# Samples' probabilities turned among the prompt's scores; the recurrent squares summed behind the last memory values, with three first halves of the mixer's output ahead

## The chip, the cores and the metric

One core of a Trainium2 chip runs the whole program. The metric is the device time of one execution in microseconds; the figures are medians of several executions of the same program.

## The reference, cut to what is touched

Two layers of a hybrid decoder over 256 prompt tokens and 8 sample tokens (264 columns) that share weights. The change lies in two places of each layer: where the mixer's two head groups are normalised and projected, and in the cross-attention.

```python
# mixing sub-layer
y_rnn = (h * gelu(u_gate))                       # h: RG-LRU state, by a scan over the tokens
mixed = concat([rmsnorm(y_pool, out_norm_pool), rmsnorm(y_rnn, out_norm_rnn)])
x = x + mixed @ w_out
# cross-attention, 4 heads of 256, 256 memory tokens
q = rmsnorm(x, norm_mem) @ w_mq
s = einsum('bthd,bmhd->bhtm', q, k) * 256 ** -0.5
p = softmax(s)
x = x + einsum('bhtm,bmhd->bthd', p, v) @ w_mo
...
# channel mixer: dense SwiGLU in layer 0, top-2-of-8 SwiGLU experts in layer 1
```

## The kernel before, in words

Features lie on the 128 partitions and tokens in the free dimension: `x` is 8 chunks of 128 features by 264 tokens. Every large weight arrives in "units" of 128 x 1024 float32 (4 chunks of 128 input features by 256 output columns), which SP streams into an 11-slot `ring` in the order of `stream_plan`. ACT copies a unit to `wh`, rounded to float32r (line 1196), DVE subtracts to get the rest in `weight_lo` (line 1605), and PE forms each product from three matmuls, high by high, high by low and low by high (`product`; lines 683 to 685 with 264 columns and three more where the last product frees the ring's slot). A pair of output tiles (256 columns of the weight) needs two units: the first half of the input features (chunks 0 to 3) and the second (chunks 4 to 7). So one half of a pair is 24 matmuls.

ACT and DVE split units ahead of PE through a `Splitter`: `S.upto(k)` stands among their other work and splits every unit up to `k` plus 2 in the streaming order. `behind(kind, l, m, ahead, last)` gives `k` from the place of unit `(kind, l, m)` in that order, so the streaming order sets how many units are split after which output tile. `wh` holds 5 units: the split of a unit waits until the unit 5 places earlier was used by PE.

Every PSUM result is a tile of `bank_plan`, and tile number n takes bank n mod 8. `take_bank(n)` makes PE wait until tile n - 8 of the same bank was read. `project_pair` takes the banks of both its tiles at once, ahead of its first matmul.

Around the mixer's end PE runs the memory's values (`mv`, four pairs), with the pool squares' sum (`psq`) ahead of the last pair and the recurrent squares' sum (`rsq`, line 721) in the middle of that pair; then the mixer's output `out`, four pairs. The first half of an `out` pair reads the normalised pool chunks (0 to 3), the second the recurrent ones (4 to 7); they come from `scaled_parts`, in which DVE scales a chunk (line 1615), ACT rounds it (line 1218) and DVE writes the rest (line 1620), after the root and its reciprocal (lines 1209 and 1600). The halves run as: pair 0 first, pair 1 first, pair 0 second, pair 1 second, then pairs 2 and 3 whole. Behind them stand the sum of squares for the next norm (line 713), which waits for the residuals (line 1641, DVE) and squares (line 1350, ACT) of all 8 tiles, a pair of the memory's keys (`kn`), and the query projection (`mq`).

On ACT the order at this place is: recurrent squares (line 1340), the 4 pool chunks, a unit, the root of `rsq`, the 4 recurrent chunks, a unit, and then `values(l, 3)` (line 1232), which copies the last two `mv` tiles out of their banks. The four kinds of PSUM tiles stand in `bank_plan` as `psq`, `mv 3` (two tiles), `rsq`, `out` (eight tiles).

In the cross-attention the samples' scores share one tile (`scs`); their 32 rows of probabilities `prs` are turned by PE (tile `pts`, line 854), and DVE spreads them into `pz` (line 1828). The prompt's scores are four tiles `sc` (two blocks t of 128 tokens by two pairs of heads, line 844; 8 matmuls of each block make 16 rows in the trace). DVE takes their maxima (lines 1818, 1819), ACT the exponentials with sums (line 1374), DVE divides (lines 1840, 1843) and signals `p_ready` for each. PE then needs `pz` for the samples' values (`sample_values(0)`, line 866) and `p_ready` of both blocks to turn the prompt's probabilities (`pt`, line 911).

## Time and profile before

| | |
|---|---|
| three runs | 1082.15, 1086.38, 1086.81 us; median 1086.38 |
| profiled execution | 1088.62 us, span 1087.0 us |
| PE busy | 1044.2 us (96%) |
| PE weight loads busy | 983.0 us (90%) |
| DVE busy | 782.3 us (72%) |
| ACT busy | 640.8 us (59%) |
| chain that ended last | PE 73%, DVE 16%, ACT 6%, DMA 3%, issue 2% |
| mean granted TensorE clock | 0.98 |

Times in the trace are microseconds from the span's start, and a row's duration can overlap its neighbour's. PE's matmul rows are pipelined: each of the 264-column float32r matmuls shows 0.28 us, while the starts lie 0.12 us apart, so lengths of stretches are read from starts. The 256-column score matmuls are plain float32 and show two rows each. A releaser behind "<-" is what ended the idle time before an instruction.

### The profile page before, as it was taken

To read this page: it belongs to the slowest core of one execution; us is meant where nothing else is said; L and a number is where in the kernel's file an instruction comes from. 1 tells how busy PE (TensorE), PEld (TensorE's weight loads), DVE (VectorE), ACT (ScalarE), POOL (GpSimd) and SP (SyncE) were. 2 spreads that over 40 slices of the span, in tenths; PEclk is the share of its full clock that TensorE was granted. 3 is DMA by queue.
4 is the path that set the end of the run, shared out by engine and by line. 5 is a ranking of instruction groups with operands and counts; after the bars stand their busy time and mean duration, and the time that the engine had idled before them with its cause. 6 is when DMAs were issued, how large, how long until landed. Compare 5 with 4: busy or idle time off the path is not lost.

```text
span 1087.0 us, 19538 instructions
## 1 busy us (share of the span) xinstructions
PE 1044.2 (96%) x7476; PEld 983.0 (90%) x7476; DVE 782.3 (72%) x1117; ACT 640.8 (59%) x852; POOL 31.0 (3%) x52
## 2 busy tenths in 40 slices
PE   6999999999999999999999997999999999999996
PEld 5999997799999999998996896999999898989995
DVE  5697753576555556698753536999989898989984
ACT  5767533464433435467533453787767776877772
POOL 0010000000000000000000011000000000000000
PEclk8999999999999999999999986999999999999998
DMA  9554559885555655554559755999989998999881
GB/s 365 156 175 148 157 167 363 315 307 175 177 182 184 178 183 187 164 156 149 174 178 360 296 213 169 358 374 351 398 302 382 359 378 296 381 342 357 324 318 42
DMA packets 65811, 278.26 MB, mean 256 GB/s; under 512 B 7568, under 2 KB 7824, under 8 KB 65088
## 3 DMA queue, kind: packets, MB, share of 16 engines
q1 hardware_dynamic: 62352, 264.33, 69.1%
q0 software_dynamic: 2944, 12.40, 3.0%
q8 instruction: 57, 0.93, 0.3%
q10 hardware_dynamic: 432, 0.38, 0.1%
q14 instruction: 26, 0.21, 0.1%
HBM read 270.03 MB, written 7.06 MB: 255 GB/s over the span
## 4 chain that ended last, share of the span: by engine, by line
PE 73%; DVE 16%; ACT 6%; DMA 3%; issue 2%; DVEq 0%; ACTq 0%; SPq 0%
PE bank L683 9%; PE bank L684 8%; PE bank L685 8%; PE bank L686 8%; PE bank L688 7%; PE bank L687 7%; DVE weight_lo L1605 5%; PE bank L675 3%; PE bank L681 3%; PE bank L680 3%; ACT wh L1196 2%; PE bank L713 2%; PE bank L1050 2%; DMA ring<-experts 2%; DVE rstd L1600 1%
## 5 line engine op out<-in xcount | busy, mean ns | idle before, releaser
L1926 DVE TENSOR_TENSOR weight_lo<-ring,wh 128x1408 fp32r<-128x1408 f32 x192 | 306.4, 1621 | 39.3 <-ACT wh L1465 36.2
L1605 DVE TENSOR_TENSOR weight_lo<-ring,wh 128x1024 fp32r<-128x1024 f32 x170 | 205.1, 1222 | 149.8 <-ACT wh L1196 149.5
L1465 ACT ACTIVATE wh<-ring 128x1408 fp32r<-128x1408 f32 x188 | 258.5, 1380 | 60.1 <-PE bank L681 49.2
L1196 ACT ACTIVATE wh<-ring 128x1024 fp32r<-128x1024 f32 x170 | 176.6, 1055 | 132.0 <-PE bank L679 108.1
L683 PE MATMUL bank<-xh,wh 128*128 128x264 f32 x812 | 237.0, 292 | 7.1 <-DVE xl L1620 4.3
L684 PE MATMUL bank<-xl,wh 128*128 128x264 f32 x812 | 231.9, 286 | 0.0
L685 PE MATMUL bank<-xh,weight_lo 128*128 128x264 f32 x812 | 231.6, 285 | 0.0
L683 PEld LDWEIGHTS bank<-xh,wh 128*128 128x128 f32 x812 | 154.0, 190 | 16.4 <-issue 11.0
L687 PE MATMUL bank<-wh,xl 128*128 128x352 f32 (+1 forms) x496 | 168.0, 339 | 0.0
L684 PEld LDWEIGHTS bank<-xl,wh 128*128 128x128 f32 x812 | 154.3, 190 | 0.1
L685 PEld LDWEIGHTS bank<-xh,weight_lo 128*128 128x128 f32 x812 | 153.9, 190 | 0.0
L686 PE MATMUL bank<-wh,gathered_hi 128*128 128x352 f32 x384 | 126.3, 329 | 3.1 <-DVE xl L2014 1.8
L688 PE MATMUL bank<-weight_lo,gathered_hi 128*128 128x352 f32 x384 | 124.2, 324 | 0.0
L687 PEld LDWEIGHTS bank<-wh,xl 128*128 128x128 f32 x496 | 93.8, 189 | 4.1
L683 PE MATMUL bank<-hidden_hi,wh 128*128 128x264 f32 (+1 forms) x266 | 76.0, 286 | 1.3 <-DVE hidden_lo L1632 1.3
L686 PEld LDWEIGHTS bank<-wh,gathered_hi 128*128 128x128 f32 x384 | 72.7, 189 | 4.6 <-issue 2.3
L684 PE MATMUL bank<-hidden_lo,wh 128*128 128x264 f32 (+1 forms) x266 | 75.3, 283 | 0.0
L685 PE MATMUL bank<-hidden_hi,weight_lo 128*128 128x264 f32 (+1 forms) x266 | 75.1, 282 | 0.0
L688 PEld LDWEIGHTS bank<-weight_lo,gathered_hi 128*128 128x128 f32 x384 | 73.0, 190 | 0.0
L681 PE MATMUL bank<-wh,xl 128*128 128x352 f32 (+1 forms) x192 | 66.4, 346 | 0.0
L683 PEld LDWEIGHTS bank<-hidden_hi,wh 128*128 128x128 f32 x266 | 50.1, 188 | 1.7 <-issue 1.6
L684 PEld LDWEIGHTS bank<-hidden_lo,wh 128*128 128x128 f32 x266 | 50.1, 189 | 0.1
(286 smaller groups left out, 1715.0 us busy)
## 6 DMA issues: line engine op xcount, KB each, us to landing
ring<-experts SPq DMA_DIRECT2D x192, 704.0 KB, 6.0
ring<-dense SPq DMA_DIRECT2D x234, 512.0 KB, 3.7
o_k<-kv POOLq DMA_DIRECT2D x2, 1024.0 KB, 7.9
o_v<-kv POOLq DMA_DIRECT2D x2, 1024.0 KB, 10.2
x<-xT SPq DMA_DIRECT2D x2, 528.0 KB, 5.0
o_y<-sq SPq DMA_DIRECT2D x4, 264.0 KB, 2.2
gatew<-gate_w POOLq DMA_DIRECT2D x2, 512.0 KB, 11.3
mem<-memT SPq DMA_DIRECT2D x1, 1024.0 KB, 13.2
```

What stands on the lines that cost most here:

```text
L675: mm(out, s_hi, m_lo, start=start, stop=False)
L681: return mm(out, s_lo, m_hi, start=False, stop=stop)
L683: mm(out, s_hi, m_hi, start=start, stop=False)
L684: mm(out, s_hi, m_lo, start=False, stop=False)
L685: return mm(out, s_lo, m_hi, start=False, stop=stop)
L686: mm(out, s_hi, m_hi, start=start, stop=False)
L687: mm(out, s_lo, m_hi, start=False, stop=False)
L688: return mm(out, s_hi, m_lo, start=False, stop=stop)
L1196: A(high(k), raw(u), ACT.Copy).then_inc(hi_ready, 1)
L1465: A(ehigh_of(jj), eraw(jj % ESLOTS), ACT.Copy).then_inc(ehi_ready, 1)
L1605: V.tensor_tensor(low(u), raw(u), high(k).bitcast(F32), ALU.subtract).then_inc(lo_ready, 1)
L1926: V.tensor_tensor(elow_of(jj % ESLOTS), eraw(jj % ESLOTS), ehigh_of(jj).bitcast(F32), ALU.subtract).then_inc(elo_ready, 1)
```

## The change

Three edits, the same in both layers.

1. PE sums the recurrent squares (`rsq`) after the second half of the last `mv` pair, not before it.
2. Of the mixer's output, the first halves of three pairs stand ahead of the first second half, in place of two. The streaming order of the units follows (`MIXED_FIRST`): the second unit of pair 0 is fourth in place of third, that of pair 1 fifth in place of fourth.
3. The turn of the samples' probabilities (`pts`) stands between the prompt's first and second block of scores in PE's order and in the bank plan, and DVE's spreading into `pz` follows the first block's maxima in place of the second's.

```diff
--- before.py
+++ after.py
@@ -109,6 +109,7 @@
 
 
 HALVES_FIRST = (0, 2, 1, 3, 4, 5, 6, 7)
+MIXED_FIRST = (0, 2, 4, 1, 3, 5, 6, 7)
 
 
 def stream_plan():
@@ -128,7 +129,7 @@
             elif kind == "mo":
                 out.extend((kind, l, i) for i in HALVES_FIRST[2:])
             elif kind == "out":
-                out.extend((kind, l, i) for i in HALVES_FIRST)
+                out.extend((kind, l, i) for i in MIXED_FIRST)
             else:
                 add(kind, l, n)
             if kind == "mq":
@@ -173,8 +174,9 @@
         out += [("mq", l, m) for m in range(4)]
         out += [("scs", l)]
         out += [("mq", l, m) for m in range(4, KC)]
-        out += [("sc", l, t, hp) for t in range(2) for hp in range(2)]
+        out += [("sc", l, 0, hp) for hp in range(2)]
         out += [("pts", l)]
+        out += [("sc", l, 1, hp) for hp in range(2)]
         out += [("pvs", l, 0)]
         out += [("pt", l, h) for h in range(NH)]
         out += [("pv", l, h) for h in range(2)]
@@ -797,13 +799,11 @@
                                 full(i, nn[mc])
                             elif mc:
                                 i.then_inc(unit_used, 1)
-                        if s == 3 and half == 0:
-                            mixer_sum("rsq", l, rsq_ready, RC)
+                mixer_sum("rsq", l, rsq_ready, RC)
                 for half in range(2):
-                    for s in range(2):
+                    for s in range(3):
                         project_pair("out", l, s, xhi, xlo, T, mixed_ready if s == 0 else None, KC * l, halves=(half,))
-                for s in range(2, 4):
-                    project_pair("out", l, s, xhi, xlo, T)
+                project_pair("out", l, 3, xhi, xlo, T)
                 norm_sum(("ssq", 3 * l + 1), 3 * l + 1)
                 project_pair("kn", l, 0, mhi, mlo, NM)
 
@@ -834,7 +834,8 @@
                 for m in range(KC):
                     wait_read(pe, tiles[key_tile(l, m)])
                     wait_read(pe, tiles[("mq", l, m)])
-                for t in range(2):
+                def prompt_scores(t):
+
                     for hp in range(2):
                         n = tiles[("sc", l, t, hp)]
                         b = take_bank(n)
@@ -847,12 +848,14 @@
                                     frees(i, ("kc", l, 15))
                         full(i, n)
 
+                prompt_scores(0)
                 n = tiles[("pts", l)]
                 b = take_bank(n)
                 pe.wait_ge(p_ready, 5 * l + 1)
                 for mc in range(MC):
                     i = nc.tensor.transpose(b[:, mc * P:(mc + 1) * P], prs[:, mc * P:(mc + 1) * P], ident)
                 full(i, n)
+                prompt_scores(1)
 
                 def sample_values(h):
 
@@ -1817,7 +1820,7 @@
                         wait_full(dve, n)
                         link(V.tensor_reduce(mx[:, j:j + 2], bank(n)[:, :].rearrange("p (h m) -> p h m", h=2), AX_X, ALU.max))
                         V.tensor_scalar(nmx[:, j:j + 2], mx[:, j:j + 2], -(HD ** -0.5), None, ALU.mult).then_inc(max_ready, 1)
-                    if t:
+                    if t == 0:
                         n = tiles[("pts", l)]
                         wait_full(dve, n)
                         for mc in range(MC):
```

PE, the last `mv` pair and the mixer's output in layer 0, first matmul of each piece with what it waits for; `wh,hidden_hi` is the memory's values, `sq,ones` the sum `rsq`, and the rest are the halves of `out`, whose tiles 0 to 7 lie in banks 2 to 7, 0 and 1. Before:

```order
L721 MATMUL bank1<-sq,ones 128x264 [waits y_rnn_squares_ready,bank_read1]
...
L686 MATMUL bank7<-wh,hidden_hi 128x256 [waits weight_lo_ready]
...
L683 MATMUL bank2<-xh,wh 128x264 [waits weight_lo_ready,mixed_ready,bank_read3,bank_read2]
...
L683 MATMUL bank4<-xh,wh 128x264 [waits weight_lo_ready,bank_read5,bank_read4]
...
L683 MATMUL bank2<-xh,wh 128x264 [waits mixed_ready,weight_lo_ready]
...
L683 MATMUL bank4<-xh,wh 128x264 [waits weight_lo_ready]
...
L683 MATMUL bank6<-xh,wh 128x264 [waits weight_lo_ready,bank_read7,bank_read6]
...
L683 MATMUL bank0<-xh,wh 128x264 [waits weight_lo_ready,bank_read1,bank_read0]
```

And now (lines are 2 to 3 further down):

```order
L688 MATMUL bank7<-wh,hidden_hi 128x256 [waits weight_lo_ready]
...
L723 MATMUL bank1<-sq,ones 128x264 [waits y_rnn_squares_ready,bank_read1]
...
L685 MATMUL bank2<-xh,wh 128x264 [waits weight_lo_ready,mixed_ready,bank_read3,bank_read2]
...
L685 MATMUL bank4<-xh,wh 128x264 [waits weight_lo_ready,bank_read5,bank_read4]
...
L685 MATMUL bank6<-xh,wh 128x264 [waits weight_lo_ready,bank_read7,bank_read6]
...
L685 MATMUL bank2<-xh,wh 128x264 [waits mixed_ready,weight_lo_ready]
...
L685 MATMUL bank4<-xh,wh 128x264 [waits weight_lo_ready]
...
L685 MATMUL bank0<-xh,wh 128x264 [waits weight_lo_ready,bank_read1,bank_read0]
```

The sum stands behind the values, and the first half of pair 2, which waits for the readers of banks 6 and 7, now stands ahead of both second halves; before it was behind them.

DVE, the residuals of the same projection: `weight_lo` rows are units split ahead, `x` rows the residuals of the tiles. Before:

```order
L1605 TENSOR_TENSOR weight_lo<-ring,wh 128x1024 [waits weight_hi_ready] x3
L1641 TENSOR_TENSOR x<-bank4,x 128x264 [waits bank_full4]
L1641 TENSOR_TENSOR x<-bank5,x 128x264 [waits bank_full5]
L1605 TENSOR_TENSOR weight_lo<-ring,wh 128x1024 [waits weight_hi_ready]
L1641 TENSOR_TENSOR x<-bank6,x 128x264 [waits bank_full6]
L1641 TENSOR_TENSOR x<-bank7,x 128x264 [waits bank_full7]
L1605 TENSOR_TENSOR weight_lo<-ring,wh 128x1024 [waits weight_hi_ready] x2
L1641 TENSOR_TENSOR x<-bank0,x 128x264 [waits bank_full0]
L1641 TENSOR_TENSOR x<-bank1,x 128x264 [waits bank_full1]
L1605 TENSOR_TENSOR weight_lo<-ring,wh 128x1024 [waits weight_hi_ready]
L1600 RECIPROCAL rstd<-rms 128x264 [waits bank_read2]
```

And now:

```order
L1608 TENSOR_TENSOR weight_lo<-ring,wh 128x1024 [waits weight_hi_ready] x4
L1644 TENSOR_TENSOR x<-bank4,x 128x264 [waits bank_full4]
L1644 TENSOR_TENSOR x<-bank5,x 128x264 [waits bank_full5]
L1608 TENSOR_TENSOR weight_lo<-ring,wh 128x1024 [waits weight_hi_ready]
L1644 TENSOR_TENSOR x<-bank6,x 128x264 [waits bank_full6]
L1644 TENSOR_TENSOR x<-bank7,x 128x264 [waits bank_full7]
L1608 TENSOR_TENSOR weight_lo<-ring,wh 128x1024 [waits weight_hi_ready]
L1644 TENSOR_TENSOR x<-bank0,x 128x264 [waits bank_full0]
L1644 TENSOR_TENSOR x<-bank1,x 128x264 [waits bank_full1]
L1608 TENSOR_TENSOR weight_lo<-ring,wh 128x1024 [waits weight_hi_ready]
L1603 RECIPROCAL rstd<-rms 128x264 [waits bank_read2]
```

One unit moved from behind the third pair of residuals (banks 6 and 7) to behind the first pair (ahead of banks 4 and 5).

DVE, the prompt's softmax in layer 0, first row of each piece; `TENSOR_REDUCE` are maxima, `COPY` the spreading into `pz`, `RECIPROCAL` the start of a division. Before:

```order
L1818 TENSOR_REDUCE small<-bank7 128x2 [waits bank_full7]
L1819 TENSOR_SCALAR small<-small 128x2 [waits dve_chain]
L1840 RECIPROCAL small<-small 128x2 [waits bank_read6,exp_half_done]
...
L1840 RECIPROCAL small<-small 128x2 [waits dve_chain,bank_read7,exp_half_done]
...
L1818 TENSOR_REDUCE small<-bank0 128x2 [waits dve_chain,bank_full0]
...
L1818 TENSOR_REDUCE small<-bank1 128x2 [waits bank_full1]
...
L1828 COPY work<-bank2 128x4x4x2 [waits bank_full2]
L1828 COPY work<-bank2 128x4x4x2
L1840 RECIPROCAL small<-small 128x2 [waits dve_chain,bank_read2,bank_read0,exp_half_done]
...
L1840 RECIPROCAL small<-small 128x2 [waits dve_chain,bank_read1,exp_half_done]
```

And now:

```order
L1821 TENSOR_REDUCE small<-bank7 128x2 [waits bank_full7]
L1822 TENSOR_SCALAR small<-small 128x2 [waits dve_chain]
L1831 COPY work<-bank0 128x4x4x2 [waits bank_full0]
L1831 COPY work<-bank0 128x4x4x2
L1843 RECIPROCAL small<-small 128x2 [waits dve_chain,bank_read0,bank_read6,exp_half_done]
...
L1843 RECIPROCAL small<-small 128x2 [waits dve_chain,bank_read7,exp_half_done]
...
L1821 TENSOR_REDUCE small<-bank1 128x2 [waits dve_chain,bank_full1]
...
L1821 TENSOR_REDUCE small<-bank2 128x2 [waits bank_full2]
...
L1843 RECIPROCAL small<-small 128x2 [waits bank_read1,exp_half_done]
...
L1843 RECIPROCAL small<-small 128x2 [waits dve_chain,bank_read2,exp_half_done]
```

The two copies stand behind the first block's maxima and ahead of all divisions; before they were behind the second block's maxima. PE turns the samples' probabilities (the source of the copies) behind 8 score matmuls in place of 16.

## Rows read from the trace of the kernel before

**Rows 1.** The page, part 1, busy time of each engine over the span.
```profile
PE 1044.2 (96%) x7476; PEld 983.0 (90%) x7476; DVE 782.3 (72%) x1117; ACT 640.8 (59%) x852; POOL 31.0 (3%) x52
```

**Rows 2.** Timeline, PE, layer 0: start us, us, instruction, [idle before <-releaser].
```profile
105.45 2.02 PE L721 MATMUL bank<-sq,ones 128*128 128x264 f32 x8 [0.44 <-ACT sq L1340]
...
111.29 0.39 PE L683 MATMUL bank<-xh,wh 128*128 128x264 f32 x1
...
113.22 0.29 PE L683 MATMUL bank<-xh,wh 128*128 128x264 f32 x1
...
116.00 0.28 PE L679 MATMUL bank<-xl,wh 128*128 128x264 f32 x1
...
118.74 0.28 PE L683 MATMUL bank<-xh,wh 128*128 128x264 f32 x1
```

**Rows 3.** Timeline, DVE, layer 0, same stretch and on to the next norm.
```profile
110.23 1.01 DVE L1620 TENSOR_TENSOR xl<-sq,xh 128x264 fp32r<-128x264 f32 x2
...
117.21 1.01 DVE L1620 TENSOR_TENSOR xl<-sq,xh 128x264 fp32r<-128x264 f32 x2
...
123.57 3.50 DVE L1605 TENSOR_TENSOR weight_lo<-ring,wh 128x1024 fp32r<-128x1024 f32 x3 [1.44 <-ACT wh L1196]
...
134.82 0.77 DVE L1641 TENSOR_TENSOR x<-bank,x 128x264 f32<-128x264 f32 x2
137.02 1.23 DVE L1605 TENSOR_TENSOR weight_lo<-ring,wh 128x1024 fp32r<-128x1024 f32 x1 [1.43 <-ACT wh L1196]
139.03 1.80 DVE L1600 RECIPROCAL rstd<-rms 128x264 f32<-128x264 f32 x1 [0.79 <-ACT rms L1209]
```

**Rows 4.** Timeline, ACT, layer 0, same stretch.
```profile
104.88 1.36 ACT L1340 ACTIVATE sq<-work 128x264 f32<-128x264 f32 x4 [2.20 <-DVE work L1784]
...
118.61 0.64 ACT L1232 ACTIVATE kv<-bank 128x256 f32<-128x256 f32 x2
...
135.94 1.04 ACT L1196 ACTIVATE wh<-ring 128x1024 fp32r<-128x1024 f32 x1
138.52 0.48 ACT L1209 ACTIVATE rms<-bank,eps 128x264 f32<-128x264 f32 x1 [1.53 <-PE bank L713]
```

**Rows 5.** Timeline, PE, layer 0: next norm's sum, last late chunk of the queries.
```profile
134.76 3.72 PE L713 MATMUL bank<-sq,ones 128*128 128x264 f32 x16
...
148.99 0.39 PE L683 MATMUL bank<-xh,wh 128*128 128x264 f32 x1
```

**Rows 6.** Timeline, PE, layer 0, from the prompt's scores to the sample's values.
```profile
177.34 7.17 PE L844 MATMUL bank<-kv,sq 128*128 128x256 f32 x32
184.35 0.38 PE L854 MATMUL bank<-con,work 128*128 128x128 f32 x2
186.14 1.91 PE L866 MATMUL bank<-ring,work 128*2 128x256 f32 x32 [1.40 <-DVEq L1582]
...
189.88 1.91 PE L866 MATMUL bank<-ring,work 128*2 128x256 f32 x32
```

**Rows 7.** Timeline, DVE, layer 0, the softmax beside those scores.
```profile
178.95 0.35 DVE L1811 TENSOR_SCALAR work<-work,small 128x256 f32<-128x256 f32 x1
...
181.83 0.17 DVE L1819 TENSOR_SCALAR small<-small 128x2 f32<-128x2 f32 x1
...
185.72 0.30 DVE L1828 COPY work<-bank 128x32 f32<-128x32 f32 x2
...
187.49 0.62 DVE L1843 TENSOR_SCALAR work<-work,small 128x256 f32<-128x256 f32 x2
```

**Rows 8.** Waits of PE, layer 1, 500 to 640 us: total, times, longest.
```profile
PE bank L721 <- ACT sq L1340: 2.2, 1, 2.2
PE bank L866 <- DVEq L1582: 1.4, 1, 1.4
```

**Rows 9.** Windows: busy of PE, PEld, DVE, ACT, POOL, then granted clock, DMA share, GB/s.
```profile
509.00:511.00 2.00, 0.01 (x1) 0.00 (x0) 1.66 (x3) 0.35 (x2) 0.88 (x3) 1.00 0.60 96
630.00:634.00 4.00, 4.00 (x23) 3.61 (x23) 0.00 (x0) 1.78 (x3) 1.09 (x2) 0.57 0.12 49
```


## The prediction

> **What bounds the kernel now.** I read the page's busy times first: PE is busy 1044.2 of 1087.0 us [rows 1], so a change of order can only win from PE's idle time or lose by adding to it. Next come PE's timeline and waits at the places that the change touches. At the mixer's end of layer 0 PE is idle 0.44 us ahead of the recurrent sum at 105.45, because ACT's four squares run from 104.88 [rows 2, 4]. PE next loses time inside the first pair's second half. Matmuls start 0.121 us apart (23 steps from 113.22 to 116.00), so a product of three takes 0.36 us and half a pair (24) 2.90 us. The first half of pair 1 ends at 116.12. The four products behind it should take 1.45 us and last until 118.74, 2.62 us: 1.17 us are spent waiting for recurrent chunks, whose last low part DVE finishes at 117.21 + 1.01 = 118.22 [rows 2, 3]. In the attention PE waits 1.40 us for `pz`, until 186.14 [rows 6]. Layer 1 has the same picture, with 2.2 us in place of 0.44 ahead of the sum, and 1.4 us for `pz` [rows 8].
>
> **The recurrent sum behind the values.** The same 8 matmul rows are issued, so the edit costs no PE work. The sum ends about 2.9 us later, but nobody needs it sooner: ACT takes its root only behind the pool chunks, after 111.2, and its new end is near 109.6 (105.0, where the values' first half ends, + 2.9 for their second half + 1.7 for the sum, whose rows last 2.02 with the overlap of the ends). Its wait disappears, and so does the gain. PE would reach the fourth pool chunk at 109.6 + 3 x 0.36 = 110.7, but DVE finishes that chunk at 110.23 + 1.01 = 111.24 whatever PE does. PE's matmul on it starts at 111.29 before [rows 2, 3], and again now. The 0.44 us becomes a wait one step further on. The same holds in layer 1: the 2.2 us moves behind the sum, where the same normalisation is late. I cost the edit at 0; if its cover (the pool chunks' lateness) were gone, 0.6 us in layer 0 would come free.
>
> **A third first half ahead.** Now the half of pair 2 should fill the wait for the recurrent chunks: 2.90 us of work cover the 2.62 - 1.45 us, a gain of 1.17 us per layer. But this half opens tiles 4 and 5, in banks 6 and 7. `project_pair` takes both banks ahead of its first matmul, and the bank plan gives bank 7 last to the first tile of `mv 3`. ACT copies this tile out in `values(l, 3)`, which starts at 118.61 [rows 4], behind the recurrent chunks and a unit; nothing in the diff moves it. Of two copies in 0.64 us the first is over near 118.95. So PE, in order, stands from 116.12 until 119.0: 2.9 us. Everything queued behind it on PE is late, both second halves among them. Against 1.17 us of waiting before, this is +1.75 us: PE ends the projection at 119.0 + 144 x 0.121 = 136.4, where before it was 116.12 + 1.17 + 17.4 = 134.7. The trace of before does not show this wait. Its lower bound is 0 (the bank is free in time, gain -1.17), its upper one the whole 2.9 us; I take the upper, as both ends are in rows and the copy's place on ACT is fixed.
>
> The Trainium skill (Perfetto Trace Analysis, Optimizing Tensor Performance, Matmuls) says that independent groups should rotate through the banks, so that the evacuation of one overlaps the matmuls of the next. The kernel does rotate; by this rule the half would run without a wait, and the sum of this part would be -1.17 us per layer; the row of the copy at 118.61 speaks against it.
>
> **The units split ahead.** Unit (out, 1) now has place 3 and (out, 3) place 4. So DVE splits four units behind the first pair of residuals, not three, and one not two behind the third. Low parts follow each other by 1.14 us (three in 3.50 with an overlap). The first residual pair now waits for PE's tiles 0 and 1, full near 125.0 (119.0 + two halves). A unit follows 2.20 us behind a pair's start (134.82 to 137.02), or 1.9 behind its second residual, so its four units start near 126.9 and end at 131.4. Each next step, residual pair to unit to residual pair, takes 2.20 + 1.14 us [rows 3]. With one unit in each gap, pairs 2, 3 and 4 start at 131.4, 134.8 and 138.1, the last 3.3 us later than before (134.82). ACT's high part followed its start by 1.12 us (135.94), and the squares lie between, so they are ready at 139.2, just ahead of PE's eighth sum matmul at 136.5 + 7 x 0.42 = 139.4 (eight in 3.72 us, the last end overlapping) [rows 5]. So the sum is not delayed, but the unit behind that pair is: its high part goes at 139.2, its low part from 140.3 to 141.45. Only then can DVE take the reciprocal, which before began at 139.03 [rows 3, 4], right after the root. The root, which PE's later sum puts 1.75 us back, would be ready at 140.8, so this adds 0.65 us. The reciprocal is 2.4 us late in all. PE hides none of that: before, it waited for chunks 4 to 7 in the query projection until 148.99 [rows 5], and they hang on the reciprocal. Cost of the two edits together: +2.4 us per layer, with bounds of -1.17 and 2.9.
>
> **The turn of the samples' probabilities.** They are divided by 178.95 + 0.35 = 179.3, and the first block ends at 177.34 + 16 x 0.22 = 180.9, so the turn waits for nothing. DVE can copy from about 182.0 (behind its maxima at 181.83), for 0.30 us, and `pz` is ready near 182.3, long before the scores end near 184.7. PE's 1.40 us for `pz` vanishes, and the samples' values run from 184.7 to 186.6. The next wait takes part of it: turning the prompt's probabilities needs both blocks' divisions. The copies now delay the first block's divisions by 0.4 us, of which 0.1 to 0.15 remain, since DVE waited for ACT there. So the last division, 187.49 + 0.62 = 188.11 before, is ready near 188.25 [rows 6, 7]. Of 16 turns 10 need only the first three divisions, then two wait until 188.35 and four follow. The end is near 189.05, where before it was 189.85. That is -0.8 us per layer, with bounds of 0 and -1.44. The loads that the samples' values set free go out earlier by as much.
>
> **The sum.** +2.4 - 0.8 = +1.6 us per layer, +3.2 us for both. Nothing behind absorbs it: the norm, the query projection and the ring's loads all start from PE. The profiled execution, 1088.62 us (span 1087.0 and 1.6 around it), becomes 1091.8. It lies 2.2 us above the median of the three runs; 1086.38 + 3.2 = 1089.6 us. About 0.5% (5.4 us) is what a measurement of this kernel can tell from no change, so the forecast is a small loss that hardly shows.
>
> **Rivals.**
> - The bank costs its 1.75 us but the reciprocal is not later than PE, or `pz` gives up to its 1.44 us. Then each layer costs +0.3 to +1.0 us, the total is +0.6 to +1.9 us, 1087.0 to 1088.3. For it: the DVE estimate rests on six steps in a row. Against: each step has a row. Chance 0.2.
> - The edits work as meant, with neither bank nor divisions in the way: -(1.17 + 1.40) x 2 = -5.1 us, 1081.2. For it: both idle times are there. Against: the copy at 118.61. Chance 0.07.
> - The clock. A stretch of 2.9 us in which PE does nothing drops the granted clock to 1.2 GHz behind it. Against: layer 1's 2.2 us of idleness left it at 1.00. For it: from 630 to 634 it was 0.57, behind narrow router matmuls, a loss of 4 x 0.43 = 1.7 us [rows 9]. It decides from the point at which the stall at bank 7 is long enough; at one such drop per layer, 3.2 + 3.4 = +6.6 us, 1093.0: slower. Chance 0.15. The Trainium skill (Perfetto Trace Analysis, Matmul Optimizations) says that the engine scales its power with utilization, so matmuls should run back to back; that speaks for this rival, and the row of layer 1's idle time does not yet bear it out.
>
> **How the numbers follow.** The forecast gets 0.53, the rivals 0.2, 0.07 and 0.15, and 0.05 is left for what I haven't seen. The range reaches from the first rival (1087.0), less the 2.5 us by which medians of few runs may differ, to the clock's 1093.0 plus 1: 1084.5 to 1094. Faster by over 0.5% needs the second rival and some scatter: 0.05. Slower by over 0.5% takes most of the clock's 0.15, and a little of the forecast and the rest: 0.18. The rest, 0.77, is within 0.5%.
>
> **What would show it.** In the profile after, the sum at line 723 has no wait for the squares, but the products on the pool chunks behind it do. The first matmul of the third first half starts near 119.0 with some 2.9 us idle before it, released by ACT's copy at line 1235, and PE's next matmuls have no gaps. Four low parts stand in a row at 126.9, and the reciprocal starts at 141.4, directly behind a low part. In the attention the samples' values have no wait, and the turns of the prompt's probabilities have one of 0.5 to 0.7 us. I am wrong if that half starts at 116.1, if the clock falls behind the stall, or if the query projection's last chunk comes less than 2 us later than 148.99.

## The result, and the profile after

| | before | after |
|---|---|---|
| median of 12 executions | 1086.53 us | 1090.45 us |
| lowest and highest | 1082.15, 1088.55 us | 1088.41, 1094.88 us |
| profiled execution, span | 1088.62, 1087.0 us | 1089.88, 1088.2 us |

The ratio is 1.0049, with a 95% interval of 1.0033 to 1.0064: slower by 0.3 to 0.6%. The medians lie 3.9 us apart; the ratio compares the means (1086.30 and 1091.58 us), which lie 5.3 us apart. The executions after the change stand in two groups, 1088.4 to 1090.8 (seven) and 1093.6 to 1094.9 us (five), and the mean granted clock of a whole execution is 0.980 to 0.983 in the first and 0.977 to 0.980 in the second.

PE's share, busy time from the page of the kernel after, where [rows 1] stood before:

```profile
PE 1041.8 (96%) x7476; PEld 978.8 (90%) x7476; DVE 782.8 (72%) x1117; ACT 641.1 (59%) x852; POOL 31.0 (3%) x52
```

PE is busy 2.4 us less in a span 1.2 us longer. Its timeline in layer 0 after the change, with the wait ahead of an instruction in brackets, answers to [rows 2]:

```profile
106.72 1.94 PE L723 MATMUL bank<-sq,ones 128*128 128x264 f32 x8
...
110.31 0.39 PE L685 MATMUL bank<-xh,wh 128*128 128x264 f32 x1
...
118.10 0.36 PE L685 MATMUL bank<-xh,wh 128*128 128x264 f32 x1 [2.80 <-issue]
```

The recurrent sum at 106.72 has no wait any more, and the third first half (the first half of pair 2, at 118.10) has one of 2.80 us. The trace names no releaser for it ("issue"). ACT in the same stretch [rows 4] has the bank's reader at that time:

```profile
103.92 1.37 ACT L1343 ACTIVATE sq<-work 128x264 f32<-128x264 f32 x4 [2.21 <-DVE work L1787]
...
117.63 0.64 ACT L1235 ACTIVATE kv<-bank 128x256 f32<-128x256 f32 x2
...
139.44 0.48 ACT L1212 ACTIVATE rms<-bank,eps 128x264 f32<-128x264 f32 x1
```

The copies of the values (line 1235) start at 117.63, and PE goes on 0.47 us later, when the first of the two is over. DVE behind it, up to the next reciprocal, answers to [rows 3]:

```profile
122.73 0.43 DVE L1644 TENSOR_TENSOR x<-bank,x 128x264 f32<-128x264 f32 x1 [2.25 <-PE bank L687]
124.19 0.43 DVE L1644 TENSOR_TENSOR x<-bank,x 128x264 f32<-128x264 f32 x1 [1.03 <-PE bank L681]
126.07 4.63 DVE L1608 TENSOR_TENSOR weight_lo<-ring,wh 128x1024 fp32r<-128x1024 f32 x4 [1.44 <-ACT wh L1199]
130.62 0.77 DVE L1644 TENSOR_TENSOR x<-bank,x 128x264 f32<-128x264 f32 x2
132.82 1.23 DVE L1608 TENSOR_TENSOR weight_lo<-ring,wh 128x1024 fp32r<-128x1024 f32 x1 [1.44 <-ACT wh L1199]
133.97 0.77 DVE L1644 TENSOR_TENSOR x<-bank,x 128x264 f32<-128x264 f32 x2
136.17 1.23 DVE L1608 TENSOR_TENSOR weight_lo<-ring,wh 128x1024 fp32r<-128x1024 f32 x1 [1.44 <-ACT wh L1199]
137.31 0.77 DVE L1644 TENSOR_TENSOR x<-bank,x 128x264 f32<-128x264 f32 x2
139.51 1.23 DVE L1608 TENSOR_TENSOR weight_lo<-ring,wh 128x1024 fp32r<-128x1024 f32 x1 [1.44 <-ACT wh L1199]
140.66 1.79 DVE L1603 RECIPROCAL rstd<-rms 128x264 f32<-128x264 f32 x1
```

DVE waits 2.25 and 1.03 us for PE's first two tiles, then does four units, three pairs of residuals and three more units, with a wait of 1.44 us for ACT's high part ahead of each group of units, and the reciprocal stands directly behind a unit. All of this trace lies 0.97 us earlier than that of before, and the difference arises before 20 us, where PE's clock was low for 3.4 us in place of 6.8. So I read distances from the start of ACT's four recurrent squares. To the reciprocal it is 140.66 - 103.92 = 36.74 us, where it was 139.03 - 104.88 = 34.15: 2.6 us more. In layer 1 it is 550.01 - 511.73 = 38.28, where it was 34.13. The rows of layer 1, first before the change, then after:

```profile
510.65 1.36 ACT L1340 ACTIVATE sq<-work 128x264 f32<-128x264 f32 x4 [3.98 <-DVE work L1784]
...
544.78 1.80 DVE L1600 RECIPROCAL rstd<-rms 128x264 f32<-128x264 f32 x1 [0.77 <-ACT rms L1209]
```

```profile
511.73 1.37 ACT L1343 ACTIVATE sq<-work 128x264 f32<-128x264 f32 x4 [3.97 <-DVE work L1787]
...
550.01 1.80 DVE L1603 RECIPROCAL rstd<-rms 128x264 f32<-128x264 f32 x1
```

PE's timeline there, and the windows around its stall:

```profile
516.14 0.36 PE L685 MATMUL bank<-xh,wh 128*128 128x264 f32 x1 [1.42 <-DVE xl L1623]
...
525.90 0.53 PE L685 MATMUL bank<-xh,wh 128*128 128x264 f32 x1 [2.79 <-issue]
```

```profile
519.00:522.00 3.00, 3.00 (x27) 3.00 (x27) 2.96 (x4) 0.00 (x0) 0.00 (x0) 1.00 0.30 68
...
526.00:529.00 3.00, 3.00 (x14) 3.00 (x15) 2.01 (x2) 1.02 (x2) 1.38 (x2) 0.50 0.01 5
```

From 519 to 522 PE is full at 1.00. Behind the wait of 2.79 us the granted clock falls to 0.50 (1.2 GHz) for some 3.5 us of full work; the row of the third first half's first matmul is 0.53 us long there and 0.36 in layer 0. That is the 1.5 us by which layer 1 is later than layer 0 at the reciprocal.

PE's timeline in layer 0's attention answers to [rows 6]:

```profile
178.92 3.72 PE L845 MATMUL bank<-kv,sq 128*128 128x256 f32 x16
182.48 0.38 PE L856 MATMUL bank<-con,work 128*128 128x128 f32 x2
182.70 3.62 PE L845 MATMUL bank<-kv,sq 128*128 128x256 f32 x16
186.25 1.91 PE L869 MATMUL bank<-ring,work 128*2 128x256 f32 x32
188.09 0.44 PE L914 MATMUL bank<-con,work 128*128 128x128 f32 x2
189.01 1.92 PE L914 MATMUL bank<-con,work 128*128 128x128 f32 x14 [0.48 <-DVEq L1585]
190.97 1.91 PE L869 MATMUL bank<-ring,work 128*2 128x256 f32 x32
192.80 3.72 PE L883 MATMUL bank<-work,kv 128*128 128x256 f32 x16
```

The last row is the prompt's values, which before the change stood here:

```profile
191.72 3.72 PE L880 MATMUL bank<-work,kv 128*128 128x256 f32 x16
```

No wait stands ahead of the samples' values (186.25), and one of 0.48 us ahead of the third turn of the prompt's probabilities (189.01). DVE beside it [rows 7]:

```profile
183.49 0.30 DVE L1831 COPY work<-bank 128x32 f32<-128x32 f32 x2
...
188.28 0.62 DVE L1846 TENSOR_SCALAR work<-work,small 128x256 f32<-128x256 f32 x2
...
189.32 0.62 DVE L1846 TENSOR_SCALAR work<-work,small 128x256 f32<-128x256 f32 x2
```

The third division (188.28) ends at 188.90, and the third turn follows it. From the first score matmul to the prompt's values it is 192.80 - 178.92 = 13.88 us, before 191.72 - 177.34 = 14.38: 0.50 us less, and 13.86 us in layer 1.

The two places cost +2.04 us in layer 0 (72.46 to 75.00 us from squares to scores, less 0.50) and +3.2 us in layer 1 (72.50 to 76.22, less 0.5). The profiled executions differ by 1.3 us only, because the other periods at 1.2 GHz do not fall in the same places in both: 1.0 us is won near the start, and the kernel before alone has one at 671 to 675 us and one at 1071 to 1074 us, together some 3 us.

### The profile page after: what moved, and what is told of

It reads as the page before. It is cut to its first block, busy times and chain, and to the rows that moved or that the text cites. A ratio compares the mean times of both kernels' runs of the same rounds, so it can differ in the third digit from the quotient of the medians.

```text
span 1088.2 us, 19538 instructions
## 1 busy us (share of the span) xinstructions
PE 1041.8 (96%) x7476; PEld 978.8 (90%) x7476; DVE 782.8 (72%) x1117; ACT 641.1 (59%) x852; POOL 31.0 (3%) x52
## 4 chain that ended last, share of the span: by engine, by line
PE 70%; DVE 17%; ACT 6%; issue 3%; DMA 3%; DVEq 0%; ACTq 0%; SPq 0%
PE bank L685 9%; PE bank L686 8%; PE bank L687 8%; PE bank L688 8%; PE bank L690 7%; PE bank L689 7%; DVE weight_lo L1608 6%; PE bank L677 3%; ACT wh L1199 3%; PE bank L683 3%; PE bank L682 3%; DMA ring<-experts 2%; PE bank L1053 1%; PE bank L883 1%; PE bank L819 1%
## 5 line engine op out<-in xcount | busy, mean ns | idle before, releaser
L1929 DVE TENSOR_TENSOR weight_lo<-ring,wh 128x1408 fp32r<-128x1408 f32 x192 | 306.3, 1621 | 37.7 <-ACT wh L1468 34.6
```

The costliest lines, as they stand in the source:

```text
L1929: V.tensor_tensor(elow_of(jj % ESLOTS), eraw(jj % ESLOTS), ehigh_of(jj).bitcast(F32), ALU.subtract).then_inc(elo_ready, 1)
```

## The experiments

Each ran against the kernel before, and each is described below the table. "Third half" is short for the third first half. "Distance" is from the start of the recurrent squares to the reciprocal of the next norm. A (c) marks a layer whose profile shows the clock at 0.50 in between.

| kernel | wait ahead of the third half | distance, layers 0 and 1 | median, before | ratio, 95% interval |
|---|---|---|---|---|
| before | none | 34.15, 34.13 | | |
| after | 2.8 | 36.74, 38.28 (c) | 1090.45, 1086.53 | 1.0049, 1.0033 to 1.0064 |
| e_bank | none | 33.72, 33.70 | 1083.75, 1085.43 | 0.9986, 0.9969 to 1.0004 |
| e_units | 2.8 | 39.48 (c), 36.73 | 1093.39, 1085.43 | 1.0077, 1.0049 to 1.0105 |
| e_turn_only | none | 34.13, 34.15 | 1084.32, 1085.43 | 0.9996, 0.9978 to 1.0013 |
| e_mixer_only | 2.8 | 38.27 (c), 38.30 (c) | 1094.31, 1085.43 | 1.0078, 1.0058 to 1.0099 |
| e_take | 1.3 | 35.26, 35.26 | 1090.42, 1085.58 | 1.0040, 1.0025 to 1.0055 |
| e_take_again | 1.3 | 35.26, 35.25 | 1087.11, 1086.17 | 1.0017, 1.0000 to 1.0033 |
| e_late | 3.7 | 39.23 (c), 39.04 (c) | 1096.82, 1085.58 | 1.0101, 1.0088 to 1.0114 |
| e_sum_back | 2.8 | 39.49 (c), 38.29 (c) | 1094.77, 1085.58 | 1.0071, 1.0049 to 1.0092 |
| e_sum_only | none | 34.14, 34.28 (c) | 1088.40, 1086.17 | 1.0011, 0.9993 to 1.0028 |
| e_early | none | 32.99, 33.01 | 1084.00, 1085.58 | 0.9978, 0.9962 to 0.9994 |
| e_best2 | none | 33.00, 32.99 | 1083.66, 1086.17 | 0.9981, 0.9962 to 1.0000 |

**The bank.** The copy of the values goes up on ACT, into the time in which ACT waits for DVE:

```diff
                 root(tiles[("rsq", l)], T, 2.0 / D)
+                values(l, 3)
                 high_parts(RC, KC)
                 S.upto(start("out", l) + 3)
-                values(l, 3)
```

> The changed kernel, but ACT copies the last two tiles of the memory's values out of their banks right behind the root of the recurrent sum, ahead of the recurrent chunks instead of behind them. Theory (bank 7 holds the third first half back): the 2.8 us idle time of PE ahead of that half is gone in both layers, the recurrent chunks do not wait, and the granted clock stays at 1.00 around 520 to 530 us. From the start of ACT's recurrent squares to the reciprocal of the next norm it takes about 33.6 us in layer 0, where it was 34.15 before the change and 36.74 with it. Time against the kernel before: -2 us (-0.2%), with no group of executions 4 us slower. Rival (the half waits for its weights or for something else): PE still idles over 2 us there, and the time stays at +4 us.

ACT, and the next reciprocal on DVE, in layer 0:

```profile
103.71 1.37 ACT L1343 ACTIVATE sq<-work 128x264 f32<-128x264 f32 x4 [2.23 <-DVE work L1787]
...
110.80 0.65 ACT L1235 ACTIVATE kv<-bank 128x256 f32<-128x256 f32 x2
```

```profile
137.43 1.79 DVE L1603 RECIPROCAL rstd<-rms 128x264 f32<-128x264 f32 x1
```

The copies run at 110.80, behind the root, and PE waits nowhere longer than 0.12 us from 104 to 137 us, neither at the third half nor for the recurrent chunks. Its work runs through, and the clock stays at 1.00 in that stretch. The distance is 33.72 us against 33.6 expected. The time fell to 0.9986 of that before, where the change had taken it to 1.0049; the interval, 0.9969 to 1.0004, includes no change and excludes the loss. So the wait is for the reader of bank 7, and it and what it draws along are the whole loss. The rival is out.

The second test of the bank leaves ACT alone, and PE takes bank 7 only ahead of the second tile:

```diff
-                bb = [take_bank(n) if 0 in halves else bank(n) for n in nn]
+                bb = [take_bank(n) if 0 in halves and (key, s, u) != ("out", 2, 1) else bank(n) for u, n in enumerate(nn)]
...
                     for u in range(2):
+                        if (key, s, half, u) == ("out", 2, 0, 1):
+                            take_bank(nn[u])
```

> The changed kernel, but PE takes bank 7 only ahead of the second tile's matmuls of the third first half, not together with bank 6 ahead of the first tile's. Theory (bank 7 alone holds the half back): 12 matmuls (1.45 us) run right behind the second first half, and PE then idles about 1.4 us instead of 2.8. From the recurrent squares to the reciprocal 35.3 us in both layers where it was 36.7 with the stall and the full clock. If the clock falls because of the length of the stall, no stretch at 1.2 GHz lies behind the shorter one, and the time is +1 us against the kernel before; rival (the clock falls for all the idle time around the place, the waits on the pool chunks too): it still falls in layer 1, and the time is +2.5 us or more.

PE in layer 0:

```profile
118.83 0.39 PE L685 MATMUL bank<-xh,wh 128*128 128x264 f32 x1 [1.29 <-ACT kv L1237]
```

The releaser is now named, ACT's copy. Wait and distance (1.29, 35.26) are as expected, and the clock stayed near the stall in both layers. The time, +4.3 us at the ratio's 1.0040, is far over the +1 expected. So the same kernel ran again.

> e_take once more, since its trace had the shorter way to the reciprocal and no fall of the clock near the stall, yet its executions took +4.3 us in place of +1. Theory (what is over is the clock elsewhere, in the router's stretch around 630 to 680 us, and differs between executions): the trace again shows a stall of 1.3 us, 35.3 us from the squares to the reciprocal and no stretch at 1.2 GHz between 115 and 130 or 520 and 535 us; time times mean granted clock lies again 1 to 1.5 us above that of the kernel before. Rival (the clock also falls behind stalls of 1.3 us): a stretch at 1.2 GHz shows there in this profile.

The trace repeated itself to 0.01 us, the clock again stayed at that place, and the time was now +1.8 us (1.0017). Neither run shows the clock falling behind the 1.3 us. But both show it low elsewhere, here in a stretch of layer 1 where the kernel before had none, 575 to 578 us, behind a wait of PE that is 2.38 us here and 1.16 us in the kernel before:

```profile
574.86 3.56 PE L821 MATMUL bank<-ring,work 128*32 128x256 f32 x32 [2.38 <-DVEq L1587]
```

**The units split ahead.** The count of units behind the first pair of residuals goes back to three:

```diff
-                        S.upto(behind("out", l, m, 5, start("kn", l) + 3))
+                        S.upto(behind("out", l, m, 4 if m < 4 else 5, start("kn", l) + 3))
...
-                        S.upto(behind(key, l, m, ahead, last))
+                        S.upto(behind(key, l, m, ahead - (key == "out" and m < 4), last))
```

> The changed kernel with the units split ahead as before the change: three behind the first pair of residuals, one behind the second, two behind the third. Theory as predicted (the unit moved ahead makes the reciprocal late): the reciprocal comes 0.6 to 1.1 us earlier than in the changed kernel, 35.6 to 36.1 us behind the start of the recurrent squares, and the time is about +2.5 us against the kernel before. Rival (the same six units and three pairs of residuals stand between the first pair and the last either way, and what is late is the first pair, which waits for PE): the reciprocal stays at 36.7 us, and the time at +4 us.

DVE in layer 1, where the clock stayed:

```profile
535.82 0.43 DVE L1644 TENSOR_TENSOR x<-bank,x 128x264 f32<-128x264 f32 x1 [1.03 <-PE bank L681]
537.69 3.50 DVE L1608 TENSOR_TENSOR weight_lo<-ring,wh 128x1024 fp32r<-128x1024 f32 x3 [1.44 <-ACT wh L1199]
...
546.66 2.36 DVE L1608 TENSOR_TENSOR weight_lo<-ring,wh 128x1024 fp32r<-128x1024 f32 x2 [1.44 <-ACT wh L1199]
...
552.28 1.80 DVE L1603 RECIPROCAL rstd<-rms 128x264 f32<-128x264 f32 x1
```

Three units stand in the first gap and two in the last, and the reciprocal comes at 36.73 us, as in the changed kernel (36.74). The moved unit costs nothing: my theory falls, and the rival holds. Six units and three pairs stand behind the first pair either way, and the chain starts when PE has filled the second tile of that pair. From DVE's residual of this tile to the reciprocal it takes 16.46 us in e_units (535.82 to 552.28) and within 0.02 us as much in the changed kernel (124.19 to 140.66), in e_bank and in both runs of e_take. What differs is the start. Before the change it was 121.71, the second of these two:

```profile
121.37 0.76 DVE L1641 TENSOR_TENSOR x<-bank,x 128x264 f32<-128x264 f32 x2
```

That is 16.83 us behind the squares, and after the change it is 20.28, 3.45 us later. The reciprocal is only 2.6 us later, because before the change DVE was through early and waited 0.79 us for the root [rows 3]. Whether that can be used was tried on top of e_bank:

```diff
-                S.upto(start("out", l) + 4)
+                S.upto(start("out", l) + 6)
                 for m in range(KC):
                     wait_read(act, tiles[("out", l, m)])
...
-                S.upto(start("out", l) + 4)
+                S.upto(start("out", l) + 6)

                 residual("out", l, 5, start("kn", l) + 3)
```

> The changed kernel with the copies of the values behind the root of the recurrent sum (no stall at bank 7), and two more units split ahead of the first pair of residuals, so two fewer behind it. Theory (the reciprocal is late because the first residuals start late and six units stand between them and the last): DVE has four units ahead of the residuals, two behind the first pair, and the reciprocal comes 32.8 us behind the recurrent squares, where it was 34.15 before the change and 33.7 with the bank free. Time -3.5 us against the kernel before. Rival (PE, not the chain of residuals, bounds the reciprocal once the bank is free): 33.7 us again, and -2 us.

DVE in layer 0:

```profile
117.99 4.63 DVE L1608 TENSOR_TENSOR weight_lo<-ring,wh 128x1024 fp32r<-128x1024 f32 x4 [0.52 <-ACT wh L1199]
122.54 0.76 DVE L1644 TENSOR_TENSOR x<-bank,x 128x264 f32<-128x264 f32 x2
124.74 2.36 DVE L1608 TENSOR_TENSOR weight_lo<-ring,wh 128x1024 fp32r<-128x1024 f32 x2 [1.44 <-ACT wh L1199]
...
137.13 1.80 DVE L1603 RECIPROCAL rstd<-rms 128x264 f32<-128x264 f32 x1
```

Four units now fill the time in which DVE had waited, two stand behind the first pair, and the distance is 33.0 us, 0.7 less than in e_bank. At the scores 0.4 us of it is left in layer 0. The time is 0.9978 of that before, the lowest of all kernels here, though its interval overlaps that of e_bank.

**The parts alone.** Without the mixer's part:

```diff
-MIXED_FIRST = (0, 2, 4, 1, 3, 5, 6, 7)
+MIXED_FIRST = (0, 2, 1, 3, 4, 5, 6, 7)
...
+                        if s == 3 and half == 0:
+                            mixer_sum("rsq", l, rsq_ready, RC)
-                mixer_sum("rsq", l, rsq_ready, RC)
                 for half in range(2):
-                    for s in range(3):
+                    for s in range(2):
...
-                project_pair("out", l, 3, xhi, xlo, T)
+                for s in range(2, 4):
+                    project_pair("out", l, s, xhi, xlo, T)
```

> The kernel before with the turn of the samples' probabilities among the prompt's scores, and nothing of the mixer's part. Theory: PE's wait of 1.40 us for pz is replaced by one of about 0.5 us ahead of the third turn of the prompt's probabilities; from the first score matmul to the first matmul of the prompt's values it takes 13.9 us where it was 14.4, in both layers. Time against the kernel before: -1.0 us (-0.1%). Rival (the whole wait comes back elsewhere in the attention): 0. Rival (the whole 1.4 us is won per layer): -2.8 us.

PE in layer 0, from the samples' values:

```profile
184.25 1.91 PE L871 MATMUL bank<-ring,work 128*2 128x256 f32 x32
...
187.00 1.91 PE L916 MATMUL bank<-con,work 128*128 128x128 f32 x14 [0.47 <-DVEq L1587]
```

The wait of 1.40 us is one of 0.47, and scores to values take 13.87 us in layer 0 and 13.76 in layer 1: 0.5 to 0.6 us won per layer. The whole time's interval includes no change, so the clock time alone would not have shown it. The other part alone, with `prompt_scores(1)` and the spreading back in their old places and the bank plan with them:

> The changed kernel with the turn of the samples' probabilities put back behind all prompt's scores: only the mixer's part is left. Theory: from the start of the recurrent squares to the first score matmul it takes 75.0 us in layer 0 (72.5 before the change), 2.5 us more, and as much or, with the clock at 1.2 GHz behind the stall, 4.2 us more in layer 1. Time against the kernel before: +5 to +6 us, about 1 us more than the changed kernel's. Rival (the mixer's part costs only the 1.6 us by which the stall exceeds the old waits): +3.3 us.

It cost more than either theory gave, +8.5 us at the ratio 1.0078. The window behind the stall in layer 0, as before busy times, clock, DMA and GB/s:

```profile
118.00:123.00 5.00, 5.00 (x31) 5.00 (x30) 1.75 (x2) 0.76 (x1) 1.12 (x2) 0.66 0.00 0
```

The 5 us behind the stall have a clock of 0.66 with PE full, 1.7 us lost. It is so in both layers: 38.3 us in place of 36.7.

The sum alone:

```diff
-                        if s == 3 and half == 0:
-                            mixer_sum("rsq", l, rsq_ready, RC)
+                mixer_sum("rsq", l, rsq_ready, RC)
```

> The kernel before with only the recurrent sum moved behind the last pair of the memory's values. Theory (the wait moves from the sum to the pool chunks and nothing is won): no wait ahead of the sum in either layer, a wait on the pool chunks of 0.5 us in layer 0 and about 2 us in layer 1, and the reciprocal 34.15 us behind the recurrent squares in both, as before. Time 0 within 1 us. Rival (the wait ahead of the sum is won): -2.6 us.

PE in layer 1:

```profile
512.92 1.94 PE L722 MATMUL bank<-sq,ones 128*128 128x264 f32 x8
516.30 0.36 PE L684 MATMUL bank<-xh,wh 128*128 128x264 f32 x1 [1.44 <-DVE xl L1623]
...
517.71 0.59 PE L684 MATMUL bank<-xh,wh 128*128 128x264 f32 x1
```

The sum (512.92) has no wait, and the pool chunks behind it have one of 1.44 us and smaller ones. The distance is unchanged in layer 0. In layer 1 it is 34.28, with the clock at 0.50 from 517.7 to 521.1, most of which hides behind the recurrent chunks' own wait. The ratio's interval, 0.9993 to 1.0028, includes no change and excludes the rival's -2.6 us. And the opposite, the changed kernel with only the sum back between the halves:

> The changed kernel with the recurrent sum put back between the halves of the last pair of the memory's values; the third first half and the turn stay. Theory (moving the sum only moves a wait, from ahead of the sum to the pool chunks): from the recurrent squares to the reciprocal 36.7 us as in the changed kernel where the clock stays, time about +4 us. In layer 1 the 2.2 us of idle time stand further ahead of the stall again; if the clock's fall hangs on both together, it falls less often, and the time is nearer +3 us. Rival (the move of the sum wins 0.4 us in layer 0 and 2.2 us in layer 1): +6.5 us.

The time, +7.7 us by the ratio, fits the rival's number but not its mechanism. The stalls are 2.8 us as before, and the wait of 2.2 us is back ahead of the sum without a gain behind it; what is longer are two stretches at 0.50, of 7 us in layer 0 and 3.5 in layer 1. The executions spread from 1088.55 to 1099.52 us. I take nothing from it on the sum beyond what e_sum_only shows.

**A longer stall.** The copy of the values goes one unit further down:

```diff
                 S.upto(start("out", l) + 3)
-                values(l, 3)
                 S.upto(start("out", l) + 4)
+                values(l, 3)
```

> The changed kernel with the copy of the values one more unit later on ACT: the stall of PE ahead of the third first half is 3.8 us instead of 2.8. Theory: the reciprocal is 1 us later, 37.7 us behind the recurrent squares where the clock stays, and the granted clock falls to 1.2 GHz behind the stall in both layers of the profiled execution, for 3 to 7 us; time +9 us against the kernel before (1 us and some 1.5 to 2 us of clock per layer more than the changed kernel). Rival (the clock's fall has nothing to do with the stall): the clock stays at 1.00 there, and the time is +6 us.

PE in layer 0:

```profile
119.57 0.36 PE L685 MATMUL bank<-xh,wh 128*128 128x264 f32 x1 [3.74 <-issue]
```

The stall is 3.7 us, the clock fell behind it in both layers, and the distances of 39.23 and 39.04 are the 37.7 expected plus 1.5 and 1.3 for the clock. The time rose to 1.0101.

**Both places mended.** e_early, with DVE's order in the attention changed as well:

```diff
+                maxima(0, 0)
+                maxima(0, 1)
+                spread()
+                divided(0, 0)
+                maxima(1, 0)
+                divided(0, 1)
+                maxima(1, 1)
+                divided(1, 0)
+                divided(1, 1)
```

> e_early, and in the attention DVE takes the maxima of the second block's first pair of heads between the two divisions of the first block, and those of the second pair behind them. Theory (the turns wait for the second block's divisions, which start late because DVE does both divisions of the first block ahead of the second block's maxima): PE's wait ahead of the third turn shrinks from 0.48 us to 0.3 us or less, and from the first score matmul to the first matmul of the prompt's values it takes 13.5 to 13.7 us instead of 13.8. Time times mean granted clock 0.3 to 0.6 us below e_early's; time -4 us against the kernel before. Rival (ACT's exponentials bound the last division): the wait stays at 0.48 us.

PE's turns in layer 1:

```profile
590.94 1.50 PE L914 MATMUL bank<-con,work 128*128 128x128 f32 x10
592.59 0.87 PE L914 MATMUL bank<-con,work 128*128 128x128 f32 x6 [0.15 <-DVEq L1585]
```

The wait is 0.15 us, and scores to values take 13.57 and 13.58 us. The step is real in the trace (0.3 us per layer), and too small for the times: 0.9981 here and 0.9978 for e_early can't be told apart.

**The clock, all profiles together.** Ten layers of the profiles have a stall of 2.8 us or more ahead of the third half (after, e_units, e_mixer_only, e_sum_back, e_late). In eight of them the clock fell to 0.50 behind it. Sixteen layers (before, e_bank, e_take, e_take_again, e_turn_only, e_early, e_best2, e_sum_only) have none so long there, and it fell in one, e_sum_only's second. To see what is left without the clock I multiply each execution's time with its mean granted clock and average. It is rough, because low clock in a wait costs nothing. It gives 1067.3 to 1068.2 us for the kernel before in the three groups of experiments, 1069.8 after the change, 1072.4 for e_mixer_only, 1073.8 for e_late, 1070.6 for e_units, 1070.8 for e_sum_back, 1069.5 and 1069.2 for the two runs of e_take, 1067.5 for e_sum_only, 1065.9 for e_turn_only, 1064.8 for e_bank, 1064.5 for e_early and 1064.0 for e_best2. The standard error of each is 0.2 to 0.5 us. For e_mixer_only this gives +5.1 us, which is twice the 2.55 us that the changed kernel's layer 0 loses from squares to scores at the full clock. For the changed kernel it gives +1.6 to +2.6 us where the traces' distances give 4.1, and no run shows why.

## Why the prediction was right, and where its steps failed

- **Sign and size.** Forecast was +3.2 us, 1089.6 us; measured was +3.9 us between the medians, 1090.45 us, inside the range. It is within 0.5% by a hair, and the interval reaches past it. That the size fits so well is in part luck: the median lies in the lower of the two groups, while the means differ by 5.3 us, and the forecast holds nothing for the clock.
- **The sum behind the values, costed at 0.** Right: the matmul on the fourth pool chunk starts at 110.31 in layer 0, which with the 0.97 us of the whole trace is 111.28, and it was forecast at 111.29. In layer 1 the wait of 2.2 us stands behind the sum now, 1.42 us of it in one piece (516.14). In e_sum_only the reciprocal of layer 0 is where it was, 34.14 us behind the squares.
- **The third half and bank 7.** Right, and the main cause: 2.80 us idle where 2.9 was forecast, given by ACT's copy. e_bank takes it away and the loss with it; e_take halves it and 1.5 us of distance go; e_late lengthens it.
- **The units split ahead.** The forecast of the reciprocal was good: 2.4 us late, measured 2.6. So were its two terms, 1.75 us for the root and 0.65 from the root to the reciprocal: in layer 0 the root is over at 139.44 + 0.48 = 139.92, 1.9 us later than before against the squares, and the reciprocal starts 0.74 us behind it. But that "four units behind the first pair of residuals, not three, and one not two behind the third" is no cause. e_units puts the unit back and nothing moves. What the sum needed was the late first pair of residuals and the fixed 16.46 us of DVE behind it. My lower bound, -1.17 us with the bank free, overlooked that too: with the third half ahead of the second halves the second tile is added 17.26 us behind the squares in e_bank, where it was 16.83, and e_bank's reciprocal comes only 0.43 us earlier than before the change.
- **The samples' turn.** The mechanism was right, but "-0.8 us per layer" was mis-sized: it is -0.50. I took the last division to be 0.14 us late. The scores start at 178.92 where they did at 177.34, 1.58 us later; the last division ends at 189.32 + 0.62 = 189.94, against 188.11 + 1.58 = 189.69, which makes it 0.25 us late. That is 0.11 of the missing 0.3 us. The rest is behind it: from the eleventh turn to the samples' second values I took 0.70 us, and it is 0.92 (190.05 to 190.97). I also took the third division as ready, and PE waited 0.48 us for it, ahead of the third turn. e_best2 shows that DVE's order was a limit: with it changed the wait stands ahead of the eleventh turn, and it takes 13.57 us, where 14.38 - 0.8 = 13.58 was forecast. (The upper bound of 1.44 us for a wait of 1.40 was a slip.)
- **The sum of the terms.** Forecast were 2.4 - 0.8 = +1.6 us per layer. The traces give 2.54 - 0.50 = +2.04 in layer 0: the mixer's term 0.14 too small, the turn's gain 0.3 too large. Layer 1 adds 1.2 us for the clock. At the query projection's last late chunk layer 0 is 2.6 us late (150.61 + 0.97, where it was 148.99). So both layers' distances without the clock's part give 4.1 us. How much the clock adds or returns in either kernel, and so how the +3.9 us of the medians or the +5.3 of the means divide, is not shown.
- **The clock.** I gave it 0.15, and argued from layer 1's 2.2 us of idle time at 1.00. That step failed, and by my own sign ("if the clock falls behind the stall") the forecast was wrong there: one row without a fall is no bound, as the fall behind a stall differs between executions. It came in eight of ten layers, and costs 1.3 to 2.8 us each time. It may be why there are two groups of times, and why kernels with the stall of 2.8 us or more lie at 1.005 to 1.010. That is argued, as one execution of each was profiled, and the executions of the kernel before, without the stall, spread over 8 us too (1082.06 to 1090.12). The rival's price of +3.4 us for two falls was fair: two falls of 3.4 us cost 3.1 in e_mixer_only. The rule cited with it (the Trainium skill, Perfetto Trace Analysis, Matmul Optimizations), that matmuls should run back to back because the engine scales its power with utilization, is borne out by these runs in direction.
- **The rule of rotating banks** (the Trainium skill, Perfetto Trace Analysis, Optimizing Tensor Performance, Matmuls) did not save the third half: rotation by eight was kept, and the stall was 2.8 us, because the copy that frees bank 7 stood behind the recurrent chunks and a unit in ACT's queue (117.63). With the copy moved (e_bank, at 110.80) the half runs without a wait, and the rule holds.

What stays open: what exactly makes the clock fall. Longer waits go with it, but it fell in e_sum_only behind waits of which the longest was 1.44 us, and not behind 1.29 us plus 1.4 us in e_take. The waits of e_sum_only, on the pool chunks of layer 1, stand in nine other profiles as well (1.41 to 1.45 us), and there the clock stayed at 1.00 through them. The 4.3 and 1.8 us of the same kernel show how much a single comparison can be off.

## What to carry to other kernels

Before work is moved into a wait, list everything that the moved work must wait for itself. Its PSUM bank counts too, and the reader that frees the bank may be late only because of its place in another engine's queue; that place was free to change here, and moving it turned a loss of 0.5% into none (0.9986, with no change inside the interval). When a chain is late, ask what starts it, before blaming the step that stands in the middle. And read a trace's distances between two events of the same layer: the total mixes in where the clock happened to be low.

## What the runs showed of the hardware

The granted clock fell to 0.50 (1.2 GHz) behind PE stalls of 2.8 us in six of eight layers and of 3.7 us in two of two, and the stretch at 0.50 lasted 3 to 4 us, or 7 us in two layers (e_units, e_sum_back), although PE was full throughout. The spells of 3 to 4 us cost 1.3 to 1.6 us of distance, the 7 us ones 2.75 us. Two profiles of one kernel (e_take) agreed within 0.01 us in the distances and still had the low clock at different places, 643 to 646 us in the first and 575 to 578 us in the second.
